# Block-diagonal gate products as three fp32r passes on two row halves, and three steps in another order

## The chip, the cores and the metric

The kernel runs on all 8 cores of one Trainium2 chip. Every core runs the same program on its own data. The metric is device microseconds of the slowest core. A profile is one execution, read on its slowest core (core 1); its times are counted from the start of that core's span.

## The reference

One layer of a hybrid decoder. One projection of rmsnorm(x) feeds three branches (retention, RG-LRU, sliding-window attention), whose gated results go through one output projection. The change touches the RG-LRU branch:

```python
conv = conv_b + sum(conv_w[j] * xc[:, j:j + T] for j in range(4))     # causal, per channel
xg = conv.reshape(B, T, 8, 64)                                         # 8 blocks of 64 channels
r = sigmoid(einsum('btnd,nde->btne', xg, w_r) + b_r)
i = sigmoid(einsum('btnd,nde->btne', xg, w_i) + b_i)
log_a = -8 * r * softplus(-lam);  a = exp(log_a)
u = sqrt(-expm1(2 * log_a)) * i * conv
h = scan(h_t = a_t * h_(t-1) + u_t)
```

All is fp32: 1024 prompt tokens, and 8 sequences of 4 sample tokens.

## The kernel before

Each core owns one chunk of 128 prompt tokens and one sample sequence, and computes what it needs of the earlier chunks (the xb columns, keys and values) itself.

**Products.** A full product is three fp32r matmuls (`three_pass`, lines 522 to 525): high part by high part, high by low, low by high. The parts come from a cut: ScalarE writes the rounded high part (`xr_hi`, `w`), VectorE subtracts it from the original for the low part. Weights and rows arrive in a ring of seven raw pieces; the list `FEED` (lines 99 to 109) gives the order of the transfers and of the cuts on ScalarE and VectorE, with the step at which each is due.

**Steps.** TensorE's order is written out by hand as 62 half steps, `hs`, of some 4 us each: `main(hs)` is the product, then the sample rows of `SAMPLE_AT`, then `side(hs)`. ScalarE and VectorE run through the same steps: at each `side(hs)`, then the pieces due, then (VectorE) `after_pieces(hs)`. Each engine works strictly in its own order; semaphores tie the orders together.

**Gates.** The RG-LRU branch is 12 jobs: three stretches of tokens (384, 384, 256 and 4 sample tokens) by four groups of 128 channels, two 64-blocks in each. VectorE's `conv(n)` runs at step `CONV_AT[n]`. TensorE's `lru_gates(n)` runs at `GATES_AT[n]`; from job 4 on ("late jobs") in the middle of the next step's product. ScalarE's `lru_sig(n)` and VectorE's `lru_m2(n)` run one step after it. `lru_gates` has four fp32 matmuls of 64 x 64 weights: both gates of the upper 64 rows and both of the lower, into two banks g0 and g1, so that g0 holds the r gate of all 128 channels. ScalarE takes a Tanh of g0 over 128 rows and two of g1 over 64 rows (its halves lie crosswise), then a Tanh, an Exp and a Square. The next job's matmuls wait until the three Tanhs of the job before are done (`gates_read`). Behind the four jobs of a stretch come a square root on ScalarE and VectorE's `lru_scan`, and the next stretch's `conv` waits for that scan.

**Other steps that the change moves.** At step 5 ScalarE copies the sample's key and value rows (`kvr_s`, line 1056), one step after the squares of the keys (`attention_keys`). TensorE's next sample rows reuse that bank and wait for the copy. GpSimd issues five transfers (attention bias, sample bias, two caches, `st_T`) and two small copies (lines 1604 to 1611) before the row scales of chunks 0 and 1 (`token_scale`), which TensorE's transpose at step 9 waits for. The rows of chunk 0, `("t", 0)`, are fetched and squared ahead of the weight pieces `("w", 2, 2)` and `("w", 2, 3)`.

Of the kernel before, what the change touches and what calls it, by code (L numbers as in the profile page):

```python
# [23 lines left out]
P = 128  # L24
# [5 lines left out]
H = 4  # L30
# [70 lines left out]
FEED += [("x", 1, None, 4), ("w", 2, 0, 5), ("w", 2, 1, 5), ("t", 0, None, 6), ("w", 2, 2, 6), ("w", 2, 3, 6), ("t", 1, None, 7),  # L101
# [65 lines left out]

LATE_JOBS = (4, 5, 6, 7, 8, 9, 10, 11)
# [20 lines left out]
def layer(nc, io):  # L189
    with ExitStack() as ctx:  # L190
# [13 lines left out]
        wg = sb("wg", [P, H, 2, HALF])  # L204
# [21 lines left out]
        with ExitStack() as r:  # L226
            next_rows = sb("next_rows", [P, 2, D], scope=r)
        with ExitStack() as r:
            rg, ig = sb("rg", [P, SEG_MAX], scope=r), sb("ig", [P, 2, SEG_MAX], scope=r)
            jobs_tt = sb("jobs_tt", [P, H, SEG_MAX], scope=r)  # L230
# [32 lines left out]
        with ExitStack() as r:  # L263
            sb("under_w0", [P, under], scope=r)
            w0 = sb("w0", [P, 2, KD * GW], F32R, scope=r)
        with ExitStack() as r:
            sb("under_ret", [P, under], scope=r)
            jobs_cv = sb("jobs_cv", [P, H, SEG_MAX], scope=r)
            jobs_aa = sb("jobs_aa", [P, H, SEG_MAX], scope=r)
            k_own = sb("k_own", [P, GW], scope=r)  # L270
            kT = sb("kT", [P, H, P], scope=r)
            sT = sb("sT", [P, GW], scope=r)
            mask = sb("mask", [P, GW], scope=r)
            ret_g = sb("ret_g", [P, GW], scope=r)
            s0 = sb("s0", [P, GW], scope=r)
            s_new = sb("s_new", [P, GW], scope=r)
            v_blk = sb("v_blk", [P, H, P], scope=r)
            mask_s = sb("mask_s", [P, P], scope=r)
            ret_g_s = sb("ret_g_s", [P, P], scope=r)
            k_s = sb("k_s", [P, P], scope=r)  # L280
            kd_s = sb("kd_s", [P, P], scope=r)
            v_s = sb("v_s", [P, P], scope=r)
            kT_s = sb("kT_s", [P, P], scope=r)
            sT_s = sb("sT_s", [P, P], scope=r)
            om_s = sb("om_s", [P, P], scope=r)
# [43 lines left out]
        def job_rows(n):  # L329
# [3 lines left out]

        pT, om_c = bias, qn
# [20 lines left out]
            chain_v chain_a chain_p stat_set warm_set q_raw_set wg_in """.split()  # L355
# [117 lines left out]
        def _(sp):  # L473
# [7 lines left out]
            for i, (kind, a, b, _) in enumerate(FEED):  # L481
# [21 lines left out]
                if (kind, a, b) == ("w", U["q"], 3):  # L503
                    sp.dma_start(wg[:].rearrange("p h g n -> p (h g n)"), io["w_gates"]).then_inc(S_["wg_in"], 16)

                    for name in ("k", "v"):
                        sp.dma_start(io[f"s_{name}_old"], io[f"cache_{name}"]).then_inc(S_["stored_cache"], 16)
# [13 lines left out]
        def _(pe):  # L521
# [174 lines left out]
            def lru_gates(n):  # L696

                pe.wait_ge(S_["conv_set"], n + 1)
                if n == 0:
                    pe.wait_ge(S_["wg_in"], 16)  # L700
                    pe.wait_ge(S_["om_c_set"], 1)
                    pe.wait_ge(S_["om_cs_set"], 1)
                else:
                    pe.wait_ge(S_["gates_read"], 3 * n)
                w, f, cv = seg_len(n), JOBS[n][1], job_rows(n)[0]
                low, high = slice(0, HALF), slice(HALF, P)
                for bank, rows, gate, out in ((g0, low, 0, low), (g1, low, 1, high), (g1, high, 1, low), (g0, high, 0, high)):
                    mm = pe.matmul(bank[out, 0:w], wg[rows, f, gate, :], cv[rows, 0:w], start=True, stop=True, skip_group_check=True)  # L708
# [176 lines left out]
            for e in range(last):  # L885
# [4 lines left out]
                if e == 0:  # L890

                    pe.wait_ge(*result_read(("k", NCH - 1)))
                    pe.wait_ge(S_["gates_read"], 3 * len(JOBS))
# [22 lines left out]
        def _(act):  # L916
# [91 lines left out]
            def lru_sig(n):  # L1008
# [10 lines left out]
                act.activation(aa[:, 0:w], g0[:, 0:w], ACT.Tanh, bias=half_b[:, f:f + 1], scale=0.5).then_inc(S_["gates_read"], 1)  # L1019
                for out, rows in ((slice(0, HALF), slice(HALF, P)), (slice(HALF, P), slice(0, HALF))):  # L1020
                    act.activation(i[out, 0:w], g1[rows, 0:w], ACT.Tanh, bias=half_b[rows, H + f:H + f + 1], scale=0.5).then_inc(  # L1021
                        S_["gates_read"], 1)
                act.wait_ge(S_["gates_read"], 3 * n + 3)
# [20 lines left out]
            def side(hs):  # L1044
# [3 lines left out]
                if hs == 4:  # L1048
                    attention_keys()
# [103 lines left out]
            def key_rows(i):  # L1153

                main_done(("k", i))
                if i == 0:
                    act.wait_ge(S_["k_own_set"], 1)
                if i >= 2:
# [45 lines left out]
        def _(dve):  # L1204
# [111 lines left out]

            def lru_m2(n):
# [52 lines left out]
            def side(hs):  # L1370
# [42 lines left out]
                if hs == 12:  # L1413
# [4 lines left out]
                    dve.memset(mix_s[:, 1, :], 0.0).then_inc(S_["mix_s_zero"], 1)  # L1418
                if hs == 19:
# [53 lines left out]
            def after_pieces(hs):  # L1473
# [10 lines left out]
                for n in range(len(JOBS)):  # L1484
                    if hs == GATES_AT[n] + 1:
                        lru_m2(n)
                    if hs == CONV_AT[n]:
                        conv(n)

# [60 lines left out]
        def _(pool):  # L1550
# [50 lines left out]
            pool.wait_ge(S_["act_cut"], feed_index("w", U["qC"], 0) + 1)  # L1601
# [10 lines left out]
            token_scale(0)  # L1612
            token_scale(1)
# [65 lines left out]
def laid_out(x):  # L1679
# [19 lines left out]
    wg = np.stack([f["w_rgate"][0], f["w_igate"][0]], axis=2).reshape(H, 2 * HALF, 2 * HALF).transpose(1, 0, 2)  # L1699
# [67 lines left out]
```

## Time and profile before

| what | value |
|---|---|
| median of 3 runs | 268.48 us (268.2 to 269.57) |
| profiled execution | 267.72 us |
| its span on the slowest core | 265.9 us (cores 265.1 to 265.9) |
| TensorE busy | 257.8 us (97%) |
| VectorE, ScalarE busy | 169.2 us (64%), 171.6 us (65%) |
| GpSimd busy | 33.8 us (13%) |
| granted TensorE clock | 1.00, cores 0.999 to 1.000 |

The profiled execution's time is 1.8 us more than its span: what lies before the first and after the last instruction. PE is TensorE's matmuls and PEld its weight loads, DVE is VectorE, ACT ScalarE, POOL GpSimd, SP SyncE. A busy share is an average over stages with different limits, so the stages are read one by one.

### The profile page before, as it was taken

Reading aid. Unit: us, or ns where it says so; the run is one execution under the profiler, and the core shown is the slowest. Engines: PE = TensorE matmul, PEld = TensorE weight load, DVE = VectorE, ACT = ScalarE, POOL = GpSimd, SP = SyncE. Lnnn points to the kernel's source line nnn. Section 1 sums busy time; section 2 is a strip of 40 time slices with the busy share of each in tenths; the row PEclk is TensorE's granted clock in tenths of the full one; section 3 lists DMA queues with packets and bytes.
Section 4 is the critical chain, followed back from the end, with each engine's and each line's share of the span. In section 5 each row is a group of like instructions: output and inputs, shape, how many; then the busy total and the mean of one; then the engine's idle time right before and its main releaser. Section 6 shows DMA issues by size and latency. Waiting matters only on the chain.

```text
span 265.9 us, 5072 instructions; the slowest of 8 cores (265.1 to 265.9 us)
## 1 busy us (share of the span) xinstructions
PE 257.8 (97%) x1974; PEld 206.4 (78%) x1974; DVE 169.2 (64%) x340; ACT 171.6 (65%) x320; POOL 33.8 (13%) x75
## 2 busy tenths in 40 slices
PE   7999789999999999999999999999999999999995
PEld 6779777998999897987766787667886778677964
DVE  2764596396868699965603389375299928893432
ACT  4676984485895266846479964797936894666300
POOL 1003386221101000040001002000000000000100
PEclk9999999999999999999999999999999999999999
DMA  7999999879948635698930002001120202176012
GB/s 178 284 331 306 351 336 310 282 179 264 282 152 251 230 120 199 206 265 185 343 95 0 2 0 79 0 8 73 41 79 2 80 0 81 26 242 230 0 58 83
DMA packets 13272, 41.45 MB, mean 156 GB/s; under 512 B 1728, under 2 KB 3024, under 8 KB 13248
## 3 DMA queue, kind: packets, MB, share of 16 engines
q1 hardware_dynamic: 11616, 38.34, 45.4%
q0 software_dynamic: 624, 1.84, 3.0%
q10 hardware_dynamic: 1008, 0.93, 1.0%
q8 instruction: 16, 0.26, 0.4%
q14 instruction: 8, 0.07, 0.1%
HBM read 39.52 MB, written 1.84 MB: 156 GB/s over the span
## 4 chain that ended last, share of the span: by engine, by line
PE 69%; ACT 7%; DMA 5%; DVE 5%; SPq 4%; POOL 4%; issue 2%; ACTq 1%; POOLq 0%; DVEq 0%
PE product L523 15%; PE product L524 14%; PE product L525 13%; DMA next_rows<-in_xs_rows 5%; PE gate L708 3%; PE state L721 2%; PE sample L574 2%; PE sample L863 2%; PE sample L523 2%; POOL stat L1561 2%; SPq L496 2%; PE sample L524 2%; PE sample L525 2%; PE gate L523 2%; PE gate L525 2%
## 5 line engine op out<-in xcount | busy, mean ns | idle before, releaser
L1232 DVE SCALAR_TENSOR_TENSOR w<-raw,ng,w 128x512 fp32r<-128x512 f32 x64 | 43.8, 744 | 15.7 <-ACT w L951 15.7
L523 PE MATMUL product<-w,xr_hi 128*128 128x512 f32 x128 | 52.7, 412 | 0.0
L525 PE MATMUL product<-w,xr_lo 128*128 128x512 f32 x128 | 50.4, 394 | 0.0
L524 PE MATMUL product<-w,xr_hi 128*128 128x512 f32 x128 | 50.4, 394 | 0.0
L951 ACT ACTIVATE w<-raw,ng 128x512 fp32r<-128x512 f32 x64 | 40.7, 714 | 4.9 <-PE product L525 2.8
L523 PE MATMUL product<-xr_hi,w 128*128 128x256 f32 (+1 forms) x112 | 32.9, 294 | 0.2
L523 PEld LDWEIGHTS product<-w,xr_hi 128*128 128x128 f32 x128 | 24.2, 189 | 9.9 <-issue 5.2
L524 PE MATMUL product<-xr_lo,w 128*128 128x256 f32 (+1 forms) x112 | 31.5, 281 | 0.0
L525 PE MATMUL product<-xr_hi,w 128*128 128x256 f32 (+1 forms) x112 | 31.4, 281 | 0.0
L525 PEld LDWEIGHTS product<-w,xr_lo 128*128 128x128 f32 x128 | 24.1, 188 | 5.7
L524 PEld LDWEIGHTS product<-w,xr_hi 128*128 128x128 f32 x128 | 24.1, 188 | 4.6
L523 PEld LDWEIGHTS product<-xr_hi,w 128*128 128x128 f32 x112 | 21.1, 188 | 2.0 <-issue 1.6
L1228 DVE TENSOR_TENSOR xr_lo<-raw,xr_hi 128x1024 fp32r<-128x1024 f32 x11 | 13.3, 1221 | 13.6 <-ACT xr_hi L939 13.6
L524 PEld LDWEIGHTS product<-xr_lo,w 128*128 128x128 f32 x112 | 21.2, 189 | 0.0
L525 PEld LDWEIGHTS product<-xr_hi,w 128*128 128x128 f32 x112 | 21.1, 188 | 0.0
L1239 DVE TENSOR_TENSOR w<-raw,w 128x1024 fp32r<-128x1024 f32 x12 | 14.1, 1221 | 8.6 <-ACT w L967 8.6
L1560 POOL TENSOR_SCALAR stat<-stat 128x1 f32<-128x1 f32 (+2 forms) x14 | 4.1, 293 | 97.7 <-ACT sq_a L1188 32.1
L1581 POOL TENSOR_TENSOR jobs_aa<-jobs_aa,cst 128x3 f32<-128x3 f32 (+1 forms) x12 | 5.2, 436 | 85.4 <-ACT rg L1032 85.4
L1305 DVE SCALAR_TENSOR_TENSOR jobs_cv<-xb,cst,jobs_cv 128x384 f32<-128x384 f32 (+2 forms) x36 | 14.9, 440 | 0.8
L1019 ACT ACTIVATE jobs_aa<-gate,half_b 128x384 f32<-128x384 f32 (+1 forms) x12 | 6.6, 548 | 11.1 <-PE gate L708 11.1
L523 PE MATMUL sample<-w,xr_hi 128*128 128x512 f32 x32 | 13.4, 420 | 0.0
L1021 ACT ACTIVATE ig<-gate,half_b 64x384 f32<-64x384 f32 (+1 forms) x24 | 13.0, 543 | 0.6
(342 smaller groups left out, 518.6 us busy)
## 6 DMA issues: line engine op xcount, KB each, us to landing
raw<-in_w_units SPq DMA_DIRECT2D x32, 512.0 KB, 6.9
raw<-in_w_out SPq DMA_DIRECT2D x12, 512.0 KB, 4.7
raw<-in_x_T SPq DMA_DIRECT2D x11, 512.0 KB, 10.5
slices<-in_slices SPq DMA_DIRECT2D x7, 384.0 KB, 9.0
raw<-in_x_rows SPq DMA_DIRECT2D x5, 512.0 KB, 11.0
first_rows<-in_x_rows SPq DMA_DIRECT2D x2, 512.0 KB, 13.6
next_rows<-in_x_rows SPq DMA_DIRECT2D x1, 512.0 KB, 17.2
bias<-in_c_bias POOLq DMA_DIRECT2D x1, 512.0 KB, 6.6
```

The costliest lines, as they stand in the source:

```text
L496: sp.dma_start(slices[:, a, 0:n], io["first_slice" if a == 0 else "slices"][max(a - 1, 0)]).then_inc(arrived(i)[0], 16)
L523: pe.matmul(out, a_hi, b_hi, start=first, stop=False)
L524: pe.matmul(out, a_hi, b_lo, start=False, stop=False)
L525: return pe.matmul(out, a_lo, b_hi, start=False, stop=last)
L708: mm = pe.matmul(bank[out, 0:w], wg[rows, f, gate, :], cv[rows, 0:w], start=True, stop=True, skip_group_check=True)
L951: ins = act.activation(w_part(a, 0)[:, k, :], src[:, kk * GW:(kk + 1) * GW], ACT.Copy, scale=ng[:, k:k + 1])
L1019: act.activation(aa[:, 0:w], g0[:, 0:w], ACT.Tanh, bias=half_b[:, f:f + 1], scale=0.5).then_inc(S_["gates_read"], 1)
L1021: act.activation(i[out, 0:w], g1[rows, 0:w], ACT.Tanh, bias=half_b[rows, H + f:H + f + 1], scale=0.5).then_inc(S_["gates_read"], 1)
L1228: ins = dve.tensor_tensor(x_cut(xr_lo, a), by_k(src), x_cut(xr_hi, a).bitcast(F32), ALU.subtract)
L1232: ins = dve.scalar_tensor_tensor(out=w_part(a, 1)[:, k, :], in0=src[:, kk * GW:(kk + 1) * GW], scalar=ng[:, k:k + 1], in1=w_part(a, 0)[:, ...
L1239: ins = dve.tensor_tensor(wo_part(a, 1), src, wo_part(a, 0).bitcast(F32), ALU.subtract)
L1305: ins = dve.scalar_tensor_tensor(out=dst, in0=src, scalar=w[j], in1=dst, op0=ALU.mult, op1=ALU.add)
```

## The change

The gates' weights and the convolution are cut into a high and a low fp32r part, and a gate job is three passes over both row halves. The two 64 x 64 weights of a half (r and i) now stand side by side as one 64 x 128 matrix, so that a matmul on the upper 64 rows fills all of g0 and one on the lower 64 rows all of g1; in the lower half r and i change places. VectorE cuts the weights once at step 25 (they now arrive in `k_dec`), and each job's convolution at `CUT_AT`. ScalarE reads the r gate with two Tanhs of 64 rows instead of one of 128, so a job's `gates_read` counts four. The high and low parts of a job lie where its `jobs_aa` and its root buffer will be written. In another order are: the rows of chunk 0 behind two weight pieces; the copy `kvr_s` ahead of `attention_keys`, at step 4; the scales of chunks 0 and 1 ahead of GpSimd's five transfers.

```diff
-FEED += [("x", 1, None, 4), ("w", 2, 0, 5), ("w", 2, 1, 5), ("t", 0, None, 6), ("w", 2, 2, 6), ("w", 2, 3, 6), ("t", 1, None, 7),
+FEED += [("x", 1, None, 4), ("w", 2, 0, 5), ("w", 2, 1, 5), ("w", 2, 2, 6), ("w", 2, 3, 6), ("t", 0, None, 6), ("t", 1, None, 7),
...
+CUT_AT = tuple(conv_at if n >= H else gates_at - 1 for n, (conv_at, gates_at) in enumerate(zip(CONV_AT, GATES_AT)))
...
-        wg = sb("wg", [P, H, 2, HALF])
+        wg_hi, wg_lo = (sb(name, [P, H, P], F32R) for name in ("wg_hi", "wg_lo"))
...
+        def conv_parts(n):
+
+            seg, f = JOBS[n]
+            return [t[:, f, :] for t in (jobs_aa_r, jobs_cv_r if seg == 0 else jobs_tt_r)]
...
-                    sp.dma_start(wg[:].rearrange("p h g n -> p (h g n)"), io["w_gates"]).then_inc(S_["wg_in"], 16)
+                    sp.dma_start(k_dec[:, 0, :], io["w_gates"]).then_inc(S_["wg_in"], 16)
...
-                pe.wait_ge(S_["conv_set"], n + 1)
+                pe.wait_ge(S_["cv_lo_set"], n + 1)
                 if n == 0:
-                    pe.wait_ge(S_["wg_in"], 16)
+                    pe.wait_ge(S_["wg_cut"], 2)
...
-                    pe.wait_ge(S_["gates_read"], 3 * n)
-                w, f, cv = seg_len(n), JOBS[n][1], job_rows(n)[0]
-                low, high = slice(0, HALF), slice(HALF, P)
-                for bank, rows, gate, out in ((g0, low, 0, low), (g1, low, 1, high), (g1, high, 1, low), (g0, high, 0, high)):
-                    mm = pe.matmul(bank[out, 0:w], wg[rows, f, gate, :], cv[rows, 0:w], start=True, stop=True, skip_group_check=True)
+                    pe.wait_ge(S_["gates_read"], 4 * n)
+                w, f, (hi, lo) = seg_len(n), JOBS[n][1], conv_parts(n)
+                halves = ((g0, slice(0, HALF)), (g1, slice(HALF, P)))
+                for weights, values, first, last in ((wg_hi, hi, True, False), (wg_hi, lo, False, False), (wg_lo, hi, False, True)):
+                    for bank, rows in halves:
+                        mm = pe.matmul(bank[:, 0:w], weights[rows, f, :], values[rows, 0:w], start=first, stop=last,
+                                       skip_group_check=True)
...
-                act.activation(aa[:, 0:w], g0[:, 0:w], ACT.Tanh, bias=half_b[:, f:f + 1], scale=0.5).then_inc(S_["gates_read"], 1)
-                for out, rows in ((slice(0, HALF), slice(HALF, P)), (slice(HALF, P), slice(0, HALF))):
-                    act.activation(i[out, 0:w], g1[rows, 0:w], ACT.Tanh, bias=half_b[rows, H + f:H + f + 1], scale=0.5).then_inc(
+                low, high = slice(0, HALF), slice(HALF, P)
+                for bank, rows in ((g0, low), (g1, high)):
+                    act.activation(aa[rows, 0:w], bank[rows, 0:w], ACT.Tanh, bias=half_b[rows, f:f + 1], scale=0.5).then_inc(
                         S_["gates_read"], 1)
-                act.wait_ge(S_["gates_read"], 3 * n + 3)
+                for bank, out, rows in ((g0, low, high), (g1, high, low)):
+                    act.activation(i[out, 0:w], bank[rows, 0:w], ACT.Tanh, bias=half_b[rows, H + f:H + f + 1], scale=0.5).then_inc(
+                        S_["gates_read"], 1)
+                act.wait_ge(S_["gates_read"], 4 * n + 4)
...
                 if hs == 4:
+                    act.wait_ge(S_["raw_read"], sample_ready("kvC"))
+                    act.activation(kvr_s[:], sample_part("kvC"), ACT.Copy).then_inc(S_["kvr_s_set"], 1)
                     attention_keys()
...
-                if hs == 5:
-                    act.wait_ge(S_["raw_read"], sample_ready("kvC"))
-                    act.activation(kvr_s[:], sample_part("kvC"), ACT.Copy).then_inc(S_["kvr_s_set"], 1)
...
                 if i == 0:
                     act.wait_ge(S_["k_own_set"], 1)
+                    act.wait_ge(S_["wg_cut"], 2)
...
+            def conv_cut(n):
+
+                cv, w, (hi, lo) = job_rows(n)[0], seg_len(n), conv_parts(n)
+                if n == 0:
+
+                    dve.wait_ge(S_["hs_done"], XB_DONE)
+                dve.wait_ge(S_["conv_set"], n + 1)
+                dve.tensor_copy(hi[:, 0:w], cv[:, 0:w]).then_inc(S_["cv_hi_set"], 1)
+                dve.wait_ge(S_["cv_hi_set"], n + 1)
+                dve.tensor_tensor(lo[:, 0:w], cv[:, 0:w], hi[:, 0:w].bitcast(F32), ALU.subtract).then_inc(S_["cv_lo_set"], 1)
...
+                if hs == 25:
+
+                    wg = k_dec[:, 0, :].rearrange("p (h n) -> p h n", h=H)
+                    dve.wait_ge(S_["wg_in"], 16)
+                    dve.tensor_copy(wg_hi[:], wg).then_inc(S_["wg_cut"], 1)
+                    dve.wait_ge(S_["wg_cut"], 1)
+                    dve.tensor_tensor(wg_lo[:], wg, wg_hi[:].bitcast(F32), ALU.subtract).then_inc(S_["wg_cut"], 1)
...
                     if hs == CONV_AT[n]:
                         conv(n)
+                    if hs == CUT_AT[n]:
+                        conv_cut(n)
...
-            pool.wait_ge(S_["act_cut"], feed_index("w", U["qC"], 0) + 1)
+            token_scale(0)
+            token_scale(1)
...
-            token_scale(0)
-            token_scale(1)
```

## Rows read from the trace of the kernel before

**Rows 1.** The page: busy time, share of span and instructions of each engine

```profile
PE 257.8 (97%) x1974; PEld 206.4 (78%) x1974; DVE 169.2 (64%) x340; ACT 171.6 (65%) x320; POOL 33.8 (13%) x75
```

**Rows 2.** Busy time by stretch: length, each engine's busy us, clock, DMA share, GB/s

```profile
56.00:133.00 77.00, 76.90 (x755) 66.34 (x755) 59.36 (x121) 48.67 (x90) 7.69 (x17) 1.00 0.77 230
...
203.00:217.00 14.00, 14.00 (x80) 9.96 (x79) 9.89 (x35) 12.72 (x28) 0.88 (x3) 1.00 0.13 39
```

**Rows 3.** TensorE's waits: us in total, times, longest

```profile
PE sample L574 <- ACT kvr_s L1056: 1.4, 1, 1.4
PE sample L574 <- DMA raw<-in_w_units: 0.9, 2, 0.6
PE turn L637 <- POOL sck L1573: 0.5, 1, 0.5
PE gate L708 <- DVE jobs_cv L1305: 0.3, 1, 0.3
PE gate L708 <- ACT ig L1021: 0.2, 1, 0.2
```

**Rows 4.** Timeline of TensorE around job 0: start us, us, instruction

```profile
132.73 0.39 PE L524 MATMUL product<-w,xr_hi 128*128 128x512 f32 x1
132.96 0.39 PE L525 MATMUL product<-w,xr_lo 128*128 128x512 f32 x1
133.28 0.88 PE L708 MATMUL gate<-jobs_tt,wg 64*64 64x384 f32 x8
134.08 0.50 PE L523 MATMUL product<-w,xr_hi 128*128 128x512 f32 x1
```

**Rows 5.** Timeline of TensorE, job 11

```profile
213.59 0.67 PE L708 MATMUL gate<-jobs_cv,wg 64*64 64x260 f32 x8
```

**Rows 6.** Groups of ScalarE instructions by line and shape: busy us, mean ns

```profile
L1021 ACT ACTIVATE ig<-gate,half_b 64x384 f32<-64x384 f32 x16 | 9.2, 577 | 0.4
...
L1021 ACT ACTIVATE ig<-gate,half_b 64x260 f32<-64x260 f32 x8 | 3.8, 474 | 0.2
```

**Rows 7.** Timeline of all engines, jobs 0 to 3

```profile
134.83 1.18 ACT L1021 ACTIVATE ig<-gate,half_b 64x384 f32<-64x384 f32 x2
...
142.47 0.88 PE L708 MATMUL gate<-jobs_tt,wg 64*64 64x384 f32 x8 [0.22 <-ACT ig L1021]
...
144.86 1.18 ACT L1021 ACTIVATE ig<-gate,half_b 64x384 f32<-64x384 f32 x2
...
146.24 0.88 PE L708 MATMUL gate<-jobs_tt,wg 64*64 64x384 f32 x8
```

**Rows 8.** Groups of VectorE instructions by line and shape: busy us, mean ns

```profile
L1228 DVE TENSOR_TENSOR xr_lo<-raw,xr_hi 128x1024 fp32r<-128x1024 f32 x11 | 13.3, 1221 | 13.6 <-ACT xr_hi L939 13.6
...
L1226 DVE TENSOR_TENSOR xr_lo<-slices,xr_hi 128x256 fp32r<-128x256 f32 x8 | 3.4, 419 | 0.0
...
L1303 DVE TENSOR_SCALAR jobs_cv<-xb,cst 128x384 f32<-128x384 f32 x4 | 1.9, 474 | 0.0
```

**Rows 9.** Timelines of VectorE and ScalarE from job 7 to job 8

```profile
179.54 1.93 DVE L1305 SCALAR_TENSOR_TENSOR jobs_cv<-xb,cst,jobs_cv 128x384 f32<-128x384 f32 x3
...
183.86 0.58 ACT L1019 ACTIVATE jobs_aa<-gate,half_b 128x384 f32<-128x384 f32 x1 [1.70 <-PE gate L708]
...
192.04 1.22 DVE L1228 TENSOR_TENSOR xr_lo<-raw,xr_hi 128x1024 fp32r<-128x1024 f32 x1 [3.29 <-ACT xr_hi L939]
...
201.88 0.16 DVE L1315 COPY tails<-xb 128x3 f32<-128x3 f32 x1
```

**Rows 10.** Timeline of TensorE, the first product of step 8 and the transpose of step 9

```profile
38.00 0.48 PE L523 MATMUL state<-w,xr_hi 128*128 128x512 f32 x1
...
44.26 0.40 PE L637 MATMUL turn<-cst,stat 128*128 128x128 f32 x2 [0.45 <-POOL sck L1573]
```

**Rows 11.** Timeline of VectorE, the last of kn

```profile
36.59 0.59 DVE L1499 SCALAR_TENSOR_TENSOR kn<-o_sum,stat,gain 128x128 f32<-128x128 f32 x2
```

**Rows 12.** Busy time by stretch, columns as in rows 2

```profile
54.00:56.00 2.00, 1.97 (x41) 1.57 (x39) 2.00 (x5) 2.00 (x5) 0.00 (x0) 1.00 0.14 21
```

More of the change, by code:

```diff
@@ L227, in layer @@
             next_rows = sb("next_rows", [P, 2, D], scope=r)
+        with ExitStack() as r:
+            sb("under_tt", [P, 3 * SEG_MAX], scope=r)
+            jobs_tt_r = sb("jobs_tt_r", [P, H, SEG_MAX], F32R, scope=r)
         with ExitStack() as r:
@@ L265, in layer @@
             w0 = sb("w0", [P, 2, KD * GW], F32R, scope=r)
+        with ExitStack() as r:
+            sb("under_jobs", [P, under], scope=r)
+            jobs_cv_r = sb("jobs_cv_r", [P, H, SEG_MAX], F32R, scope=r)
+            jobs_aa_r = sb("jobs_aa_r", [P, H, SEG_MAX], F32R, scope=r)
         with ExitStack() as r:
@@ L354, in layer @@
             tails_set s_fin_set y_done y_set ys_set stored_cache stored_kv stored_ret stored_tails stored_y
-            chain_v chain_a chain_p stat_set warm_set q_raw_set wg_in """.split()
+            chain_v chain_a chain_p stat_set warm_set q_raw_set wg_in wg_cut cv_hi_set cv_lo_set """.split()
         S_ = {n: ctx.enter_context(nc.semaphore(n)) for n in names}
@@ L892, in _ @@
                     pe.wait_ge(*result_read(("k", NCH - 1)))
-                    pe.wait_ge(S_["gates_read"], 3 * len(JOBS))
+                    pe.wait_ge(S_["gates_read"], 4 * len(JOBS))
                 wait_cut(feed_index("o", e))
@@ L1698, in laid_out @@
         ret_g_s[rows] = f["ret_norm_g"].reshape(H, P)[h]
-    wg = np.stack([f["w_rgate"][0], f["w_igate"][0]], axis=2).reshape(H, 2 * HALF, 2 * HALF).transpose(1, 0, 2)
+    wg = np.stack([f["w_rgate"][0], f["w_igate"][0]], axis=2)
+    wg[1::2] = wg[1::2, :, ::-1]
+    wg = wg.reshape(H, 2 * HALF, 2 * HALF).transpose(1, 0, 2)
     shared = {"w_units": units, "w_out": w_out, "ret_g_s": ret_g_s, "ret_g": f["ret_norm_g"][0],
```

## Prediction

> **What bounds the kernel now.** I began with the page's busy shares: TensorE is busy 257.8 us of a span of 265.9 [rows 1]. Then I read busy time stage by stage. From 56 to 133 us TensorE is busy 76.90 of 77 us, and in 203 to 217 all 14.00, at a granted clock of 1.00, the upper of its two levels [rows 2]. So a microsecond taken from TensorE's own stream is a microsecond of the kernel, but only where nothing else comes last. In 203 to 217 ScalarE is busy 12.72 of 14 us and VectorE 9.89: three engines run nearly abreast there. The third view was the list of TensorE's waits. Three lines stand at 30 to 45 us: 1.4 us for ScalarE's copy kvr_s, 0.9 us for two pieces of weights, 0.5 us for GpSimd's sck. Two are ahead of the gates: 0.3 us for VectorE's convolution and 0.2 us for ScalarE's second Tanh [rows 3]. The last two are short, but they say that at those places VectorE and ScalarE have no time to spare. The change gives both of them more to do.
>
> **The gate block on TensorE.** One job is 8 instructions (each fp32 matmul is recorded as two). At 384 columns the block lasts 0.88 us [rows 4], at 260 columns 0.67 [rows 5]: 0.21 us for 124 columns, or 1.69 ns a column. The fp32r products beside it start 0.23 us apart for 512 columns [rows 4], 0.45 ns a column. After the change a job is six such matmuls of 64 rows, two in each of three rounds. If the two of a round run together, 3 x 0.45 = 1.35 ns a column replaces 1.69, which saves 0.13 us at 384 columns and 0.09 at 260. If they run one behind the other it is 2.70 ns, and each block costs 0.39 (0.26) more. No row shows a 64 x 128 tile. The nearest is the block of before itself: it has two matmuls on the upper and two on the lower rows, and 1.69 ns for four fp32 matmuls is 0.42 ns each, less than the 0.45 of one fp32r product. Tiles therefore do overlap in it, with upper and lower rows in different banks, as after the change. I take -0.13.
>
> The Trainium skill, "TensorEngine Tiling (Array Packing)", Key Properties, says that different tiles can load weights and multiply in parallel; the block's 1.69 ns agrees. By that rule the block has three rounds, and without it six. It also says under Restrictions and Gotchas that row tiles must not use one bank at the same time; the change keeps one bank for each half, so by this too three rounds.
>
> **ScalarE.** The Tanh over 128 rows becomes two over 64 rows. An instruction's time does not fall with its rows: 577 ns for 64 x 384 and 474 for 64 x 260 [rows 6], and two at 384 take 1.18 us, 0.59 each [rows 7]. So each job costs ScalarE 0.59 us more (0.49 in jobs 8 to 11). ScalarE goes from job 0's Tanhs (134.83) to job 2's (144.86) with no wait noted at its instructions, and TensorE's gate 2 at 142.47 is noted as waiting for ScalarE's ig, job 1's last Tanh. Job 2's last Tanh ends at 144.86 + 1.18 = 146.04, and gate 3 starts at 146.24 [rows 7]. Each Tanh must be over before the next job may overwrite the banks. After: gate 2 comes 2 x 0.59 - 0.13 = 1.05 us later and gate 3 3 x 0.59 - 0.13 = 1.64 later; behind block 3, itself 0.13 shorter, TensorE is **1.5 us late**. Nothing hides this: TensorE's next instruction stands in order behind the gate.
>
> **VectorE.** Each job gets a cut: a copy and a subtraction of the convolution, waiting for each other. The subtraction follows the rows of 256 and 1024 columns, 419 and 1221 ns [rows 8]: 0.15 us and 1.04 ns a column, so 0.55 at 384 and 0.42 at 260. No row copies so much from SBUF; below, 0.16 us (the 3-column copy, rows 9), above, the subtraction's 0.55, and nearest is the one-tensor instruction of the convolution at 474 ns [rows 8], which has two more operands. I take 0.40 (0.33). A cut is then 0.95 us (0.75), bounds 0.7 and 1.1.
> Jobs 0 to 3: VectorE is near idle; cuts 2 and 3 stand behind the previous jobs' products, but still end before TensorE arrives, since ScalarE is later. Jobs 4 to 6: the 1.5 us by which TensorE is late covers them. Job 7: its convolution ends at 179.54 + 1.93 = 181.4, and gate 7 starts near 183.0 (its result is read at 183.86) [rows 9]. ScalarE runs late by the 1.5 us and by two more Tanhs, and hands VectorE the ring piece ahead of this convolution some 2.4 us late; 181.4 + 2.4 + 0.95 = 184.75, while TensorE, with blocks 4 to 6 shorter by 0.4, comes at 183.0 + 1.1 = 184.1. Behind gate 7 TensorE is 1.6 us late.
> **Job 8** is the worst. The chain from gate 7 goes over job 7 on ScalarE, the root, a ring piece (VectorE takes it at 192.04), the scan and the convolution, which ends at 201.88, and TensorE already waits for it [rows 3, 9]. One Tanh (0.59) and one cut (0.75) lie on it: 1.6 + 1.34 = 2.95 late, 2.85 behind the shorter block. In jobs 9 to 11 VectorE needs 0.75 more each; cuts 9 and 10 just fit into the room that the delay gives, cut 11 misses by 0.5, three blocks give back 0.27. **Sum of the gate stage: +3.1 us** (terms 1.5, 0.1, 1.25, 0.25). The last scan is some 4 us late, but the output weights that wait for it are cut well ahead of their use, so nothing is added at the end.
>
> **The cut of the weights** at step 25 (a copy and a subtraction of 512 columns, some 1.1 us) stands in VectorE's queue in a stretch of which it works 59.36 of 77 us [rows 2]. Behind it wait weight pieces and the xb columns that free two banks; TensorE wants those two steps later, at some 4 us a step. I cost it at nothing; without that cover it is 1.1 us. The weights' transfer goes into the still unused k_dec and is as large as before; ScalarE's new wait for this cut, ahead of its first k_dec, comes seven steps later and is over by then.
>
> **The three reorderings** act at 30 to 45 us. The copy kvr_s, ahead of the key squares, removes the 1.4 us wait, and the two weight pieces, ahead of a row piece in SyncE's queue, the 0.9. But the next step, at 38.00, cannot start before VectorE has written kn, the last of it at 36.59 + 0.59 = 37.2 [rows 10, 11]; what stands before kn on ScalarE and VectorE takes the same total as before. So at most 38.00 - 37.25 = 0.75 us of 2.3 comes through. GpSimd's scales for chunks 0 and 1 then no longer stand behind five DMA issues and two copies. The scale of chunk 0 now waits for a square that ScalarE does two weight pieces later, but chunk 1's square, the last one that matters, keeps its place, as the total ahead of it is the same. So the 0.45 us wait at 44.26 goes [rows 10]. Together **-1.2 us**; bounds 0 and the 2.8 us of the three waits [rows 3]. The five transfers issued later on GpSimd's queue (attention bias, caches, state_T) join the same backlog, which is over by 54 us: 21 GB/s in 54 to 56 [rows 12]. VectorE wants state_T near 55, so I cost their move at nothing; if late, it takes back up to the 1.2 us.
>
> **Sum:** +3.1 - 1.2 = +1.9 us. On the profiled execution's 267.72 us (span 265.9) that is 269.6. The median of the runs shown is 268.48, 0.76 above it, so I forecast **270.4 us**.
>
> **Rivals.**
> (a) The halves do not overlap: 0.39 + 0.13 = 0.52 us more a block at 384 columns, 0.35 at 260. Blocks 0, 3 and 7 to 11 count, as the others hide behind ScalarE: 3 x 0.52 + 4 x 0.35 = 3.0 us, less what VectorE's waits absorb (0.6): 272.8. For it: no such tile is in the trace; against it: the 1.69 ns.
> (b) The front gains nothing, because state_T or another landing comes last: 270.4 + 1.2 = 271.6.
> (c) Only the first segment's price is paid: once TensorE is 1.5 us late, VectorE and ScalarE have room for all later cuts, because I overrate what is chained at job 8. Then +1.5 - 1.2 = +0.3: 268.8. Against it stands the wait of 0.3 at job 8.
> (d) **Faster**: the gates stay bound by TensorE. That needs ScalarE to come through jobs 0 to 2 no later, so an added Tanh under about 0.1 us, for instance if half the rows took half the time. Then -1.2 and 8 x 0.13 + 4 x 0.09 = -1.4: 265.9. Against it: 577 ns for 64 rows beside a wait of 0.2 us that is already there. It decides as soon as an added Tanh falls below 0.3 us.
>
> **How the numbers follow.** Forecast 0.50 (own range 269.6 to 271.4), a 0.10, b 0.10, c 0.20, d 0.10. The range 268.5 to 272.7 takes in b, c and nearly a, and leaves out d and the ends. About 0.5% (1.34 us) is what a measurement of this kernel can tell from no change: slower is over 269.8, faster under 267.1. Slower: nine tenths of the forecast, a and b, 0.65; same: c and the rest, 0.25; faster: d, 0.10.
>
> **What will show it.** Right: gate 2 and 3 waiting for the last of four Tanhs by over 1 us each or together 1.6; a wait of 1.3 to 2 us ahead of gate 8 for the cut; blocks of 0.7 to 0.8 us at 384 columns; the step at 38.00 beginning near 37.2. Wrong: blocks over 1.1 us (a); the first gate no earlier than 133.28 (b); gate 8 no later than gate 3, measured from gate 0 (c); Tanhs under 0.4 us (d).

## The result, and the profile after

The changed kernel takes 272.24 us (median of four runs; three lie within 271.63 to 272.31), the kernel before 268.34 us on the same chip (268.19 to 269.57). The ratio is 1.014, 95% interval 1.0116 to 1.0164: by it 3.8 us **slower**, by the medians 3.9. The forecast was 270.4 us, within 268.5 to 272.7: direction and range held, but the loss is twice the 1.9 us that I had summed. The profiled execution took 272.31 us, with a span of 270.5 on core 1, the slowest.

In the fourth run of the result (297.69 us), and often in the experiments' runs, some cores stood at a mean granted clock of 0.82 to 0.96; such cores are left out of everything below, and where too few executions were without them no ratio is given. As most of the effects are below 1%, I also use the **mean span of the cores at full clock** (granted 0.998 or more) over all executions of a kernel, against that of the kernel before run beside it (264.84 to 264.97 us); the half-widths are 95% and take the cores as independent.

First the page of the kernel after, busy time by engine, and under it two stretches (columns as in [rows 2]):

```profile
PE 258.8 (96%) x1950; PEld 209.9 (78%) x1950; DVE 179.5 (66%) x366; ACT 178.1 (66%) x332; POOL 32.5 (12%) x75
```

```profile
56.00:133.00 77.00, 77.00 (x763) 66.35 (x755) 61.28 (x123) 48.03 (x88) 7.63 (x17) 1.00 0.77 224
203.00:217.00 14.00, 12.26 (x60) 8.94 (x59) 13.47 (x49) 9.66 (x22) 0.50 (x2) 0.88 0.13 39
```

Against [rows 1] VectorE works 10.3 us more and ScalarE 6.5. Against [rows 2], 56 to 133 us is as full as before. Part of the loss shows in the second stretch, and twice: TensorE is busy 12.26 us instead of all 14, and its granted clock is 0.88 instead of 1.00. TensorE's waits, in the form of [rows 3]:

```profile
PE gate L722 <- DVE jobs_tt_r L1344: 2.6, 2, 1.7
PE gate L722 <- ACT ig L1039: 2.0, 2, 1.5
PE turn L886 <- DVE tok L1545: 1.4, 1, 1.4
PE product L536 <- DVE w L1250: 1.4, 1, 1.4
PE product L536 <- DVE xr_lo L1246: 0.6, 1, 0.6
PE state L536 <- DVE kn L1537: 0.5, 1, 0.5
```

All three waits that the reorderings were to remove are gone from this core, and three others stand near their places: for w at 28.77 us, for kn at 37.98, for xr_lo at 44.65. The gates wait 4.6 us in place of 0.5. The wait for tok is ahead of TensorE's first matmul, in both kernels. Now the gate blocks on TensorE, of jobs 0, 2, 3, 7 and 8 (start us, us, instruction, wait ahead of it):

```profile
132.99 0.39 PE L538 MATMUL product<-w,xr_lo 128*128 128x512 f32 x1
133.31 0.44 PE L722 MATMUL gate<-jobs_aa_r,wg_hi 64*128 64x384 f32 x2
133.59 0.34 PE L722 MATMUL gate<-jobs_cv_r,wg_hi 64*128 64x384 f32 x2
133.77 0.33 PE L722 MATMUL gate<-jobs_aa_r,wg_lo 64*128 64x384 f32 x2
134.03 0.50 PE L536 MATMUL product<-w,xr_hi 128*128 128x512 f32 x1
...
143.57 0.44 PE L722 MATMUL gate<-jobs_aa_r,wg_hi 64*128 64x384 f32 x2 [1.45 <-ACT ig L1039]
...
147.88 0.44 PE L722 MATMUL gate<-jobs_aa_r,wg_hi 64*128 64x384 f32 x2 [0.53 <-ACT ig L1039]
...
185.15 0.45 PE L722 MATMUL gate<-jobs_aa_r,wg_hi 64*128 64x384 f32 x2 [0.85 <-DVE jobs_tt_r L1344]
...
205.48 0.39 PE L722 MATMUL gate<-jobs_aa_r,wg_hi 64*128 64x260 f32 x2 [1.74 <-DVE jobs_tt_r L1344]
```

Six matmuls start in three pairs, and the block fills 1.04 us from the start of the product ahead to that of the product behind, against 1.12 in [rows 4]. The distances between gates are the same on all cores to some 0.05 us, except that gate 9 follows gate 8 by 3.5 us on five cores and by 5.1 on three. From gate 0 to 3, 3 to 7, 7 to 8 and 8 to 11, in us:

| kernel | 0 to 3 | 3 to 7 | 7 to 8 | 8 to 11 | sum |
|---|---|---|---|---|---|
| before, core 1 | 12.96 | 36.68 | 19.02 | 11.65 | 80.31 |
| after, core 3 (clock 1.000) | 14.57 | 37.24 | 20.32 | 11.70 | 83.83 |
| after, core 1 (clock 0.994) | 14.57 | 37.27 | 20.33 | 13.06 | 85.23 |

Behind gate 8 the two kinds of core part. Busy time by stretches of 2 us, first of core 1, then of core 3 (the column behind POOL is the granted clock):

```profile
202.00:204.00 2.00, 1.74 (x8) 1.09 (x6) 1.85 (x7) 1.28 (x1) 0.00 (x0) 1.00 0.00 0
204.00:206.00 2.00, 0.52 (x6) 0.42 (x6) 1.93 (x9) 0.00 (x0) 0.00 (x0) 1.00 0.01 4
206.00:208.00 2.00, 2.00 (x9) 1.59 (x8) 1.93 (x9) 1.78 (x4) 0.00 (x0) 0.78 0.00 0
208.00:210.00 2.00, 2.00 (x6) 1.54 (x5) 1.97 (x5) 1.90 (x6) 0.08 (x1) 0.50 0.04 8
210.00:212.00 2.00, 2.00 (x12) 1.15 (x11) 1.89 (x7) 1.60 (x6) 0.22 (x1) 0.87 0.38 55
```

```profile
202.00:204.00 2.00, 0.35 (x2) 0.00 (x0) 1.93 (x9) 0.00 (x0) 0.00 (x0) 1.00 0.02 4
204.00:206.00 2.00, 1.91 (x12) 1.55 (x13) 1.89 (x8) 1.18 (x3) 0.00 (x0) 1.00 0.00 0
206.00:208.00 2.00, 2.00 (x14) 1.41 (x12) 1.97 (x7) 1.91 (x4) 0.00 (x0) 1.00 0.00 0
208.00:210.00 2.00, 2.00 (x18) 1.74 (x15) 1.93 (x6) 1.94 (x8) 0.30 (x1) 1.00 0.30 53
```

Both cores stood idle for 1.74 us ahead of gate 8. On core 1 the granted clock then fell to 0.50, the lower of the two levels (1.2 GHz), from about 207 to 210 us: in 208 to 210 TensorE is "busy" all the time with 6 matmuls of 512 columns that start 0.43 us apart, where core 3 starts such matmuls 0.23 us apart. A busy share alone would have hidden this; the clock column shows it. It costs such a core 1.4 us by gate 11. The time of the kernel is that of its slowest core, and in each of the three executions of 271.63 to 272.31 us two to four cores were such cores.

### The profile page after: what moved, and what is told of

It is laid out like the page before. It is cut to its first block, busy times and chain, and to the rows that moved or that the text cites. A ratio compares the mean times of both kernels' runs of the same rounds, so it can differ in the third digit from the quotient of the medians.

```text
span 270.5 us, 5063 instructions; the slowest of 8 cores (267.6 to 270.5 us)
## 1 busy us (share of the span) xinstructions
PE 258.8 (96%) x1950; PEld 209.9 (78%) x1950; DVE 179.5 (66%) x366; ACT 178.1 (66%) x332; POOL 32.5 (12%) x75
## 4 chain that ended last, share of the span: by engine, by line
PE 64%; ACT 14%; DVE 7%; DMA 7%; SPq 3%; issue 2%; POOL 2%; ACTq 0%; DVEq 0%
PE product L536 14%; PE product L537 13%; PE product L538 13%; DMA raw<-in_w_units 7%; PE sample L587 3%; ACT ig L1039 3%; ACT jobs_aa L1036 2%; PE sample L878 2%; PE gate L722 2%; PE state L736 2%; PE gate L536 2%; PE sample L536 2%; PE gate L538 2%; PE gate L537 2%; PE sample L537 2%
## 5 line engine op out<-in xcount | busy, mean ns | idle before, releaser
L1036 ACT ACTIVATE jobs_aa<-gate,half_b 64x384 f32<-64x384 f32 (+1 forms) x24 | 13.0, 540 | 10.6 <-PE gate L722 10.3
```

The costliest lines, as they stand in the source:

```text
L1036: act.activation(aa[rows, 0:w], bank[rows, 0:w], ACT.Tanh, bias=half_b[rows, f:f + 1], scale=0.5).then_inc(S_["gates_read"], 1)
```

## The experiments

My theory after the trace: the gates cost 3.5 us where I had summed 3.1; ScalarE's added Tanh is most of that, whatever name the wait carries; the clock's fall comes from the idle time and adds about 1 us; the reorderings give back less than half of the 1.2 us. Rivals: VectorE's cut is the main cost, as the waits at gates 7 and 8 say; the clock falls for another reason; the halves do not overlap. All results:

| kernel | ratio to before (95%) | cores at full clock, us | against before | cores with a fallen clock |
|---|---|---|---|---|
| after, once more | 1.0146 (1.0124 to 1.0168) | 267.88 +- 0.24 | +2.91 | 19 of 46 |
| reorderings alone | 0.9983 (0.9954 to 1.0011) | 264.33 +- 0.11 | -0.51 | 0 of 70 |
| gates alone | none | 268.30 +- 0.19 | +3.46 | 11 of 42 |
| idle time filled, first run | none | 267.84 +- 0.19 | +3.00 | 0 of 22 |
| idle time filled, second run | 1.011 (1.0086 to 1.0135) | 267.78 +- 0.13 | +2.90 | 0 of 44 |
| one Tanh for r | none | 264.64 +- 0.13 | -0.20 | 1 of 44 |
| cut alone | 0.9997 (0.9979 to 1.0015) | 265.22 +- 0.10 | +0.25 | 0 of 78 |
| halves in turn | none | 267.77 +- 0.18 | +2.89 | 8 of 26 |
| two reorderings | none | 264.41 +- 0.18 | -0.47 | 0 of 30 |
| chunk 1's rows later | 1.0004 (0.999 to 1.0018) | 264.94 +- 0.10 | +0.06 | 0 of 98 |
| last gates a step later | 1.0177 (1.0149 to 1.0204) | 269.99 +- 0.19 | +5.02 | 24 of 52 |
| all gates spread | 1.0432 (1.0402 to 1.0463) | 276.8 (none at full clock) | | 48 of 48 |

**The reorderings alone**, on the kernel before:

```diff
-FEED += [("x", 1, None, 4), ("w", 2, 0, 5), ("w", 2, 1, 5), ("t", 0, None, 6), ("w", 2, 2, 6), ("w", 2, 3, 6), ("t", 1, None, 7),
+FEED += [("x", 1, None, 4), ("w", 2, 0, 5), ("w", 2, 1, 5), ("w", 2, 2, 6), ("w", 2, 3, 6), ("t", 0, None, 6), ("t", 1, None, 7),
...
                 if hs == 4:
+                    act.wait_ge(S_["raw_read"], sample_ready("kvC"))
+                    act.activation(kvr_s[:], sample_part("kvC"), ACT.Copy).then_inc(S_["kvr_s_set"], 1)
                     attention_keys()
...
-            pool.wait_ge(S_["act_cut"], feed_index("w", U["qC"], 0) + 1)
+            token_scale(0)
+            token_scale(1)
...
```

> The kernel before with the three reorderings alone (kvr_s ahead of the key squares, two weight pieces ahead of a row piece, GpSimd's scales ahead of its transfers); nothing of the gates is changed. By the prediction's step this gains 1.2 us: 267.1, ratio 0.9955, the first gate about 1.2 us earlier on every core, no wait for sck or kvr_s. By the trace after (first gate 132.87 on the mean of eight cores against 133.11) it gains 0.2 us: 268.1, ratio 0.999, with a new wait of about 0.6 us for xr_lo ahead of the step at 44 us in the place of the one for sck.

They gain 0.51 us, a little under half of the 1.2. The waits of one of its cores (core 2) at 20 to 60 us:

```profile
PE state L523 <- DVE kn L1498: 1.1, 1, 1.1
PE product L523 <- DVE xr_lo L1227: 0.6, 1, 0.6
```

On this core the waits of [rows 3] are gone; cores 0, 1 and 7 still wait 0.6, 1.5 and 1.1 us for pieces of weights. The step at 44 us waits 0.6 us for xr_lo on seven of eight cores. The edit on GpSimd also drops its wait for `act_cut`, which was not tried by itself. **The gates alone** are the reverse, the changed kernel with the three orders of before (one of the three shown):

```diff
-FEED += [("x", 1, None, 4), ("w", 2, 0, 5), ("w", 2, 1, 5), ("w", 2, 2, 6), ("w", 2, 3, 6), ("t", 0, None, 6), ("t", 1, None, 7),
+FEED += [("x", 1, None, 4), ("w", 2, 0, 5), ("w", 2, 1, 5), ("t", 0, None, 6), ("w", 2, 2, 6), ("w", 2, 3, 6), ("t", 1, None, 7),
...
```

> The changed kernel with the three reorderings taken back; the gates as changed. By the prediction's sum the gates alone cost 3.1 us: 271.4, ratio 1.0115. By the trace after they cost more: 3.5 us from the first to the last gate on every core, about 1.4 us more on the cores whose clock falls behind gate 8, so 272.4, ratio 1.015. First gate where it was before.

Cores at full clock lose 3.46 us, and 11 of 42 fall in clock and end at 269.92 in the mean, 1.6 us later. 3.46 - 0.51 = 2.95 is what the whole change shows at full clock (2.91), within the half-widths, so the two parts add up.

**ScalarE's share.** The r gate's Tanh is one instruction again; for the second 64 rows it reads the other gate's sums:

```diff
-                for bank, rows in ((g0, low), (g1, high)):
-                    act.activation(aa[rows, 0:w], bank[rows, 0:w], ACT.Tanh, bias=half_b[rows, f:f + 1], scale=0.5).then_inc(
-                        S_["gates_read"], 1)
+                act.activation(aa[:, 0:w], g0[:, 0:w], ACT.Tanh, bias=half_b[:, f:f + 1], scale=0.5).then_inc(S_["gates_read"], 1)
...
```

> The changed kernel with the r gate's Tanh as one instruction over the 128 rows of gate0, so three Tanhs a job as before; its second 64 rows then take the other gate's sums, which changes the result. If the added Tanh sets gates 2 and 3 (0.59 us a job), gate 3 follows gate 0 by about 12.7 us (before 12.96, after 14.57), gate 8 follows gate 7 by 19.75 (after 20.33), and the whole gains some 2.2 us: 270.0, ratio 1.006. If VectorE's cut takes the place as what comes last, gate 3 gains but gate 7 or gate 8 gives it back, and it stays above 271.5, ratio 1.012.

It gains more than I expected: 3.1 us, from +2.91 to -0.20. The distances between gates (core 1) are 12.95, 36.35, 19.72 and 11.72 us: against after the Tanh is worth 1.62 us up to gate 3, 0.9 up to gate 7 and 0.6 at gate 8. What is left of the waits from 56 us on:

```profile
PE gate L722 <- DVE jobs_tt_r L1342: 1.1, 1, 1.1
PE gate L722 <- ACT ig L1037: 0.3, 1, 0.3
```

Two of the waits had stood under VectorE's name (2.6 us). The one at gate 7 vanished altogether and the one at gate 8 fell from 1.74 to 1.1, though VectorE does just what it did: for 1.5 of the 2.6 us its cut was only the last link behind a late ScalarE.

**VectorE's share.** The changed kernel with the four fp32 matmuls and three Tanhs of before; the cuts are made and waited for, but what is multiplied is the uncut convolution, by the gate weights' high part alone (the loop's head and its first matmul shown):

```diff
-                for weights, values, first, last in ((wg_hi, hi, True, False), (wg_hi, lo, False, False), (wg_lo, hi, False, True)):
-                    for bank, rows in halves:
-                        mm = pe.matmul(bank[:, 0:w], weights[rows, f, :], values[rows, 0:w], start=first, stop=last,
+                for bank, rows, gate, out in ((g0, low, 0, low), (g1, low, 1, high), (g1, high, 1, low), (g0, high, 0, high)):
+                    mm = pe.matmul(bank[out, 0:w], wg_hi[rows, f, gate * HALF:(gate + 1) * HALF].bitcast(F32), cv[rows, 0:w],
...
```

> The changed kernel with the gate matmuls and the three Tanhs of the kernel before: the cuts are still made and waited for, but TensorE multiplies the uncut convolution, by the high part of the gate weights alone. If VectorE's cut costs by itself what the sums say (three Tanhs with the cut and the new matmuls cost 0.3 us, and the new matmuls save 1.4), it ends 1.7 us behind the kernel with the reorderings alone: 1.2 us behind the kernel before, ratio 1.0045. If the cut hides and the new matmuls save nothing, it ends with the reorderings alone: ratio 0.998.

It stands between the two expectations: 0.25 us behind the kernel before, so the cut costs 0.76 beside the reorderings alone (-0.51). Distances: 13.06, 36.66, 19.84, 11.72 (core 0); nearly all of it is 0.82 at job 8. With the kernel of one Tanh, the matmuls are then worth 0.25 + 0.20 = 0.45 us, not the 1.4 of eight and four full savings. The steps at full clock are thus -0.51 (order), +0.76 (cut), -0.45 (matmuls) and +3.11 (Tanh), which by construction make +2.91. By the half-widths the first three hold to some 0.2 us and the Tanh to 0.3, and they are worth this in this sequence: what the cut would cost behind four Tanhs was not measured by itself.

**The clock.** Seven products into the bank that gate 8 is about to overwrite, while TensorE would stand idle:

```diff
+                if n == 8:
+                    pe.wait_ge(S_["gates_read"], 4 * n)
+                    for _ in range(FILL):
+                        pe.matmul(g0[:], xr_hi[:, KD // 2, x_block(9)], w_part(U["k"], 0)[:, KD // 2, :], start=True, stop=True)
                 pe.wait_ge(S_["cv_lo_set"], n + 1)
```

> The changed kernel, and TensorE does seven products of 512 columns into the free bank gate0 while it would stand idle ahead of gate 8 (7 x 0.23 = 1.6 of the 1.74 us); their result is overwritten by the gate. If the idle time is what takes the granted clock down behind gate 8, all cores stay at 1.00, gate 9 follows gate 8 by 3.5 us on all of them instead of 5.1 on some, and the slowest core ends some 1 us earlier: 271.2, ratio 1.0105. If the clock falls for another reason (the gates' own shape, or the chip as a whole), cores at 0.994 stay and so does the time: 272.2, ratio 1.014.

In the first run 22 cores can be used, and all kept the full clock. For the ratio there is a second run, and one of the changed kernel:

> The changed kernel with TensorE's idle time ahead of gate 8 filled by seven products, as before, to have its time against the kernel before. If the idle time takes the clock down: no core at 0.994, gate 9 behind gate 8 by 3.5 us on every core, ratio 1.0105 (the changed kernel: 1.014 and 1.0146). If not: cores at 0.994 and 1.014.

> The changed kernel once more, on the chip of the runs beside it, as their base. If the clock's fall behind gate 8 belongs to the kernel, some of the cores stand at 0.994 again (10 of 28 in the runs after the prediction) and end 1.3 to 1.6 us behind the others; cores at 1.00 end about 3.0 us behind those of the kernel before.

The ratio is 1.011 against 1.014 and 1.0146: about 0.9 us. The intervals of the ratios overlap; the counts of cores are what decides. No core out of 66 in both runs fell; without the products it was 10 of 28, 11 of 42 and 19 of 46. The mean at full clock is the same (267.8), so the products cost nothing and give only the clock. Core 1 of the second run, stretches as above:

```profile
202.00:204.00 2.00, 1.88 (x10) 1.22 (x10) 1.93 (x9) 0.00 (x0) 0.00 (x0) 1.00 0.01 4
204.00:206.00 2.00, 2.00 (x13) 1.60 (x14) 1.89 (x7) 1.42 (x3) 0.00 (x0) 1.00 0.00 0
206.00:208.00 2.00, 2.00 (x14) 1.31 (x12) 1.97 (x7) 1.88 (x4) 0.00 (x0) 1.00 0.00 0
208.00:210.00 2.00, 2.00 (x15) 1.82 (x14) 1.93 (x7) 1.97 (x7) 0.30 (x1) 1.00 0.28 86
```

**The halves in turn**, to see whether the overlap hangs on neighbours in the queue:

```diff
-                for weights, values, first, last in ((wg_hi, hi, True, False), (wg_hi, lo, False, False), (wg_lo, hi, False, True)):
-                    for bank, rows in halves:
+                for bank, rows in halves:
+                    for weights, values, first, last in ((wg_hi, hi, True, False), (wg_hi, lo, False, False), (wg_lo, hi, False, True)):
```

> The changed kernel with the six matmuls of a gate in another order: three passes of the upper 64 rows, then three of the lower. If the halves run together because neighbours in the queue lie on different rows, they now run one behind the other but for one pair: the block at 384 columns goes from 0.75 to about 1.0 us, and the gates 3 to 4, 4 to 5, 9 to 10 stand 0.2 to 0.3 us further apart; in all 1 to 2 us more. If the array overlaps them whatever the order, or if they never overlapped (0.75 us for six one behind the other), nothing changes.

Nothing changes, and the trace tells which of the two reasons it is. Job 0 on core 0:

```profile
132.09 0.45 PE L722 MATMUL gate<-jobs_aa_r,wg_hi 64*128 64x384 f32 x2
132.37 0.34 PE L722 MATMUL gate<-jobs_cv_r,wg_hi 64*128 64x384 f32 x2
132.55 0.34 PE L722 MATMUL gate<-jobs_aa_r,wg_lo 64*128 64x384 f32 x2
132.82 0.50 PE L536 MATMUL product<-w,xr_hi 128*128 128x512 f32 x1
```

The first pass of the lower rows is fourth in the kernel's order, and still it starts beside the first pass of the upper ones: the pairs are those of the other order. Rival (a) is out.

**Two reorderings**: kvr_s and GpSimd's scales, with the row piece of chunk 0 left ahead of the weight pieces. Against the kernel of the reorderings alone:

```diff
-FEED += [("x", 1, None, 4), ("w", 2, 0, 5), ("w", 2, 1, 5), ("w", 2, 2, 6), ("w", 2, 3, 6), ("t", 0, None, 6), ("t", 1, None, 7),
+FEED += [("x", 1, None, 4), ("w", 2, 0, 5), ("w", 2, 1, 5), ("t", 0, None, 6), ("w", 2, 2, 6), ("w", 2, 3, 6), ("t", 1, None, 7),
```

> The kernel before with two of the three reorderings (kvr_s, GpSimd's scales); the row piece stays ahead of the two weight pieces. If the move of the weight pieces is worth its wait (0.9 us in the trace of before), this gains less than the three together: cores at the full clock 264.7 to 264.9 instead of 0.5 under the kernel before. If ScalarE's chain to xr_lo is what comes last ahead of the step at 44 us, that chain has the same length with and without the move, and it gains the same 0.5 us.

It gains 0.47 us, as much as all three: the move of the weight pieces is worth nothing that shows. Waits for these pieces are back (1.1 us on core 6), and the one for xr_lo is gone. **Chunk 1's rows later** goes on from the three, again against the reorderings alone:

```diff
-FEED += [("x", 1, None, 4), ("w", 2, 0, 5), ("w", 2, 1, 5), ("w", 2, 2, 6), ("w", 2, 3, 6), ("t", 0, None, 6), ("t", 1, None, 7),
-         ("x", 2, None, 8)]
+FEED += [("x", 1, None, 4), ("w", 2, 0, 5), ("w", 2, 1, 5), ("w", 2, 2, 6), ("w", 2, 3, 6), ("t", 0, None, 6), ("x", 2, None, 8),
+         ("t", 1, None, 8)]
```

> The kernel before with the three reorderings, and the row piece of chunk 1 also behind the input piece of the step at 44 us, in SyncE's queue and so in ScalarE's: its square (1.1 us) then no longer stands ahead of the copy tok and of the cut xr_lo. If that chain is what holds the step at 44 us (the wait of 0.6 us for xr_lo), the wait goes and the cores end about 0.5 us earlier than with the three alone, 1.0 us before the kernel before: ratio 0.996. If GpSimd's scale of chunk 1 now comes last instead, a wait for sck is back and nothing is gained: 0.998.

The second case came true, at a higher price: against the three alone 0.57 us is lost. Its core 2, 20 to 60 us:

```profile
PE turn L637 <- POOL sck L1572: 1.2, 1, 1.2
PE state L523 <- DVE kn L1498: 0.8, 1, 0.8
```

The wait for xr_lo is gone and one of 1.2 us for sck is back: nothing is left of the gain. ScalarE's square of chunk 1 stands either ahead of xr_lo or ahead of GpSimd's scale, and the step at 44 us needs both.

**Two tries at a faster version** ask for the gates later, so that TensorE finds them ready.

```diff
-GATES_AT = (32, 33, 34, 35, 40, 41, 43, 44, 50, 51, 52, 53)
+GATES_AT = (32, 33, 34, 35, 40, 41, 43, 44, 51, 52, 53, 54)
```

> The changed kernel with the gates of jobs 8 to 11 one step later (steps 52 to 55). If the wait ahead of gate 8 is only a matter of when TensorE asks, it goes, and the clock's fall with it: cores at 1.00 end 1.7 us earlier than in the changed kernel, no core at 0.994, ratio to the kernel before 1.004. If the last scan then comes last (the output weights' cut waits for it), the output stage gives it back: ratio 1.012 or more.

```diff
-CONV_AT = (21, 22, 24, 25, 38, 40, 41, 42, 48, 49, 50, 51)
-GATES_AT = (32, 33, 34, 35, 40, 41, 43, 44, 50, 51, 52, 53)
+CONV_AT = (21, 22, 24, 25, 39, 40, 41, 42, 49, 50, 51, 52)
+GATES_AT = (32, 33, 35, 36, 41, 42, 44, 45, 52, 53, 54, 55)
...
-                if hs == 57:
+                if hs == 58:
                     dve.wait_ge(S_["lru_set"], len(JOBS))
```

> The changed kernel with the gates spread so that TensorE should find each of them ready: jobs 2 and 3 one step later, jobs 4 to 7 one, jobs 8 to 11 two, and the convolutions of jobs 4 and 8 to 11 one, the product with the last scan one. If the waits at gates 2, 3, 7 and 8 (4.6 us in the trace after) are all that the gates cost, what stays is TensorE's shorter blocks (1.4 us) and the reorderings (0.5): 1.6 to 1.9 us faster than the kernel before, ratio 0.994. If ScalarE or VectorE have no room at any place (a rate, not a delay), the waits come back at gates 3 or 11 or ahead of the output weights: ratio over 1.0.

Both are slower. It is not the last scan that gives the first one back: on core 2 the wait ahead of gate 8 is gone, but gate 11 now waits 2.15 us for ig. ScalarE around it:

```profile
203.91 1.14 ACT L1180 ACTIVATE k_dec<-product,sck 128x128 f32<-128x128 f32 x4 [3.94 <-PE product L538]
...
216.63 0.42 ACT L1050 ACTIVATE rg<-jobs_aa 128x260 f32<-128x260 f32 x1 [2.40 <-DVE jobs_tt L1350]
216.95 0.67 ACT L1191 ACTIVATE v_t<-sample,stat 128x512 f32<-128x512 f32 x1
217.52 0.96 ACT L1036 ACTIVATE jobs_aa<-gate,half_b 64x260 f32<-64x260 f32 x2
```

A step number places a gate's Tanhs in ScalarE's queue and its products in VectorE's as well. A step later, job 9's square stands 2.4 us behind VectorE, and all of job 10 behind it. The clock's fall moved with the wait: on core 1 gate 11 starts behind 2.13 us of idle time, and the granted clock, still 1.00 behind gate 8, is 0.55 in the stretch of 2 us from 220 us on. In the second, as its other case had it, the waits come back: on core 2 2.5 us ahead of gate 2 for VectorE's cut, 1.2 ahead of gate 4 and 3.1 ahead of gate 11 for ig. The distances grow everywhere (19.60 from gate 0 to 3, core 0). How the three queues would have to be laid out anew was not tried. The fastest version found is the kernel before with the reorderings, 0.5 us ahead at full clock; its ratio, 0.9983, cannot be told from 1.

## Why the prediction was right in direction and half in size

**Gate blocks**: the halves overlap, as forecast. The saving is smaller: 0.08 us at 384 columns (1.12 to 1.04 us between the products around it) where I took 0.13. All twelve blocks together are worth 0.45 us, not 1.4.

**ScalarE**: the price of an instruction was right; the groups by shape of the kernel after show it:

```profile
L1036 ACT ACTIVATE jobs_aa<-gate,half_b 64x384 f32<-64x384 f32 x16 | 9.2, 575 | 6.6 <-PE gate L722 6.4
...
L1036 ACT ACTIVATE jobs_aa<-gate,half_b 64x260 f32<-64x260 f32 x8 | 3.8, 472 | 4.0 <-PE gate L722 3.9
```

575 ns for 64 rows, as [rows 6] had it for ig, and [rows 9] has 0.58 us for 128 rows of as many columns: the rows hardly count. The Trainium skill, "ScalarE: Activation LUTs", What ACT_TABLE_LOAD costs, gives about 280 ns + 0.833 ns a column for an ACTIVATE on 128 rows whose bias is read per row, as here. By it 384 columns on 128 rows take about 600 ns, an estimate; the 0.58 us measured are near it. Gate 3 came 1.61 us later from gate 0 (forecast 1.64). Too small was its sum: I gave ScalarE 1.5 us at gates 2 and 3 and 0.6 at job 8; it is 3.1, as 0.9 more comes in from gate 3 to gate 7. There I had summed 0.1 us for all causes, and the distance grew by 0.56 to 0.59.

**VectorE**: the copy takes 0.36 us and the subtraction 0.56 (0.29 and 0.43 at 260 columns), where I took 0.40 and 0.55. Gate 7 to 8 grew by 1.31 (forecast 1.2 from start to start: 1.34 for one Tanh and one cut, less 0.13 for the shorter block 7; the experiments give 0.6 for the Tanh and 0.7 to 0.8 for the cut). Gates 9 to 11 lost 0.05, not 0.25. At full clock the gate stage costs 3.46 us against my +3.1: that sum holds to 0.4, partly by luck, as the 0.5 us that it lacks up to gate 7 are met in part by 0.2 too much behind gate 8.

**The cut of the weights, the moved transfers, the last scan**: nothing of them comes last, as forecast; 56 to 133 us is as full as before and no wait for state_T shows.

**The reorderings failed in size**: "So at most 38.00 - 37.25 = 0.75 us of 2.3 comes through" and "So the 0.45 us wait at 44.26 goes", together -1.2 us. The waits for kvr_s and sck went; 0.51 us came of it. The first took kn as fixed at 37.2, but kn moved: on the mean of the eight cores it is ready at 37.42 us, before at 37.08, so step 8's product starts 0.31 us earlier (37.48, before 37.79) and not 0.75. With two reorderings, the weight pieces left in their place, kn is not later (36.45 us on cores 0, 1, 6 and 7, 36.51 with no reordering, 36.87 with all three), so the move of these pieces is the likely cause, not a shown one. The second followed the scales, the thing named by the wait, and not the next thing that the step at 44 us needs, xr_lo, which lies behind the same ScalarE queue: step 10's product starts 0.25 us earlier (44.21, before 44.46), so nothing was added there. In core 1's trace alone the gain was nil: step 8 starts at 37.98 and step 10's product at 44.65, where the kernel before has 38.00 [rows 10] and 44.42; TensorE had waited 1.41 us at 28.77 for a cut of weights, ahead of which ScalarE had waited 2.01 us for a row piece.

```profile
37.98 0.50 PE L536 MATMUL state<-w,xr_hi 128*128 128x512 f32 x1 [0.53 <-DVE kn L1537]
...
44.65 0.36 PE L536 MATMUL product<-xr_hi,w 128*128 128x256 f32 x1 [0.61 <-DVE xr_lo L1246]
```

Of the signs that I had named for being right, three showed: the waits ahead of gates 2 and 3 (1.45 and 0.53 us), the 1.74 us ahead of gate 8, and blocks of 0.72 us. The fourth did not (step 8 near 37.2), and the sign of rival (b) did: the first gate starts at 133.31 on core 1, no earlier than 133.28.

**Not in the sum**: what TensorE's wait does to its clock. The clock of 1.00 in [rows 2] was carried on, although the same text forecast 1.3 to 2 us of idle time ahead of gate 8. It is 0.9 us of the kernel's time.

So +3.1 - 1.2 = +1.9 became +3.46 - 0.51 + 0.9 = about +3.85 us, beside 3.8 to 3.9 measured; the terms are not known well enough for so close a match to mean much. The measured time lies outside the forecast's own range (269.6 to 271.4) and above rival (b) at 271.6, whose mechanism, a gain at the front that another chain swallows, is what happened by half. That the whole range held was luck: it reached to 272.7 to take in most of rival (a), and the halves of which (a) speaks do overlap.

## What to carry to other kernels

Splitting an instruction over rows doubled its time on ScalarE here (0.58 us for 128 rows, 575 ns for each 64), so a change that spares TensorE 0.08 us a block and takes 0.6 us of ScalarE needs room there, counted job by job through the buffers that the jobs share. The name at a wait is the last link: leave out each suspect and see whether the wait goes. Of the 2.6 us noted for VectorE, 1.5 went when ScalarE was relieved. Where a sum puts idle time into TensorE's stream, add what the clock may do behind it.

## What the runs showed of the hardware that was not expected

- After an idle time of 1.74 us TensorE's granted clock fell to 0.50 for some 3 us on part of the cores (40 of 116 in the runs of the change and of its gates alone), and kept 1.00 on the others with the same idle time; with TensorE kept at work there, on none of 66. Where only 1.13 us of it was left (one Tanh, cut alone) it fell on 1 of 122, and behind the 1.45 us ahead of gate 2 all eight cores of the profiled execution kept it. The Trainium skill, "TensorE: Matmul & The Clock Gate", Part 1, says that the clock follows how busy the array has been; the fall, and its absence where the idle time is filled, agree. It also says that the point at which the clock rises varies from run to run; here the falls, too, differ between cores with the same idle time. What decides for a single core stays open.
- Row halves are fed each in its own order: a matmul on the lower 64 rows started beside the first one on the upper rows though two of those stood ahead of it in the kernel's order (both start at 132.09 us on core 0 of the halves in turn, the second ones 0.28 us later). So TensorE's "own order" does not hold between the two halves of the array.
